# Levels of a chunked recurrence in 64x64 tiles of the array instead of 128x128

## The diff under test

X, XT and Y hold, for the first six block sizes, only the two diagonal blocks of 64 x 64 of each matrix, rows 0-63 and 64-127 as two halves of the partitions and 64 columns wide. Each product of levels one to five becomes two products of 64x64 tiles, at rows and columns 0-63 and 64-127 of the array. The sixth level makes only the block that couples the halves, and the solve takes the upper rows from a copy, `Xtop`. The first level is held in a tile of its own, `N0`, masked per half. The score products alternate between the row halves and the banks, with the half dense piece between their two rounds instead of behind them. In chunk 1 the products with the state take two heads at once. VectorE's norm of chunk 0 goes from between levels one to four of chunk 1 to behind the last level. GpSimd's work is unchanged.

```diff
-        X, XT = view(4096, CH, P), view(5120, CH, P)
-        Yl = view(6144, CH, P)
+        X, N0 = view(4096, CH, HF), view(4608, CH, HF)
+        XT, Xtop = view(5120, CH, HF), view(5632, CH, HF)
+        Yl = view(6144, CH, HF)
...
                     for half in range(2):
-                        for b, lhs, i in ((4, bT, 0), (5, bT, 1), (6, kT_c, 0), (7, kT_c, 1)):
-                            rows = slice(64 * i, 64 * i + 64)
+                        for b, lhs in ((4, bT), (6, kT_c)):
                             open_bank(b)
+                            open_bank(b + 1)
                             for j in range(2):
                                 q = 2 * half + j
-                                mm = pe.matmul(PS[:, b, 256 * j:256 * j + 256], lhs[rows, q, :],
-                                               krT[rows, q, :, :].rearrange("p a t -> p (a t)"),
-                                               start=True, stop=True)
-                            close_bank(b, mm)
-                    dense_piece(layer, rest[CHUNK_BLOCKS[c]], 1, tiles=(1,))
+                                for i, rows in enumerate(SIDES):
+                                    mm = pe.matmul(PS[:, b + i, 256 * j:256 * j + 256], lhs[rows, q, :],
+                                                   krT[rows, q, :, :].rearrange("p a t -> p (a t)"),
+                                                   start=True, stop=True)
+                                    if j:
+                                        close_bank(b + i, mm)
+                        if half == 0:
+                            dense_piece(layer, rest[CHUNK_BLOCKS[c]], 1, tiles=(1,))
...
                         for i in range(4):
-                            mm = pe.matmul(PS[:, b, i * P:(i + 1) * P], Nl[0][:, 4 * h + i, :], ident,
-                                           start=True, stop=True)
+                            for rows in SIDES:
+                                mm = pe.matmul(PS[rows, b, i * HF:(i + 1) * HF], N0[rows, 4 * h + i, :],
+                                               ident[rows, rows], start=True, stop=True)
...
                                 hh = 4 * h + i
-                                mm = pe.matmul(PS[:, b, i * P:(i + 1) * P], N[:, hh, :], X[:, hh, :],
-                                               start=True, stop=True)
+                                for rows in SIDES[0:1] if k == LEVELS - 1 else SIDES:
+                                    outs = SIDES[1] if k == LEVELS - 1 else rows
+                                    mm = pe.matmul(PS[outs, b, i * HF:(i + 1) * HF], N[rows, hh, outs], X[rows, hh, :],
+                                                   start=True, stop=True)
...
+                            if k == LEVELS - 1:
+                                b = 4 + 2 * h
                                 open_bank(b)
                                 for i in range(4):
                                     hh = 4 * h + i
-                                    l, r, side = (Yl, XT, 1) if which == "xt" else (XT, Yl, 0)
-                                    o = PS[:, b, i * HALF_COLS:(i + 1) * HALF_COLS]
-                                    mm = pe.matmul(o.rearrange("p (a r) -> p a r", r=2 ** k), l[:, hh, :],
-                                                   side_of(r[:, hh, :], k, side), start=True, stop=True)
+                                    mm = pe.matmul(PS[SIDES[0], b, i * HF:(i + 1) * HF], Yl[SIDES[1], hh, :],
+                                                   XT[SIDES[1], hh, :], start=True, stop=True)
+                                close_bank(b, mm)
+                                continue
+                            for b, l, r, side in ((5 + 2 * h, XT, Yl, 0), (4 + 2 * h, Yl, XT, 1)):
+                                open_bank(b)
+                                for i in range(4):
+                                    hh = 4 * h + i
+                                    for rows in SIDES:
+                                        o = PS[rows, b, i * SIDE_COLS:(i + 1) * SIDE_COLS]
+                                        mm = pe.matmul(o.rearrange("p (a r) -> p a r", r=2 ** k), l[rows, hh, :],
+                                                       side_of(r[rows, hh, :], k, side), start=True, stop=True)
...
-                        mm = pe.matmul(o, SCk[:, hh, 0, :], vh, start=True, stop=(c == 0))
-                        if c:
-                            mm = pe.matmul(o, krT[:, q, 0, :], state[:, q, 64 * (hh % 2):64 * (hh % 2) + 64],
-                                           start=False, stop=True)
+                        if c and hh % 2 == 0:
+                            pe.matmul(PS[:, 2, q * P:(q + 1) * P], krT[:, q, 0, :], state[:, q, :],
+                                      start=True, stop=False)
+                        mm = pe.matmul(o, SCk[:, hh, 0, :], vh, start=(c == 0), stop=(c == 0 or hh % 2 == 1))
...
-                    for hh in range(CH):
-                        mm = pe.matmul(PS[:, 3, hh * HD:(hh + 1) * HD], XT[:, hh, :], tmp[0][:, hh * HD:(hh + 1) * HD],
-                                       start=True, stop=True)
+                    for hh, cols in heads:
+                        pe.matmul(PS[lo_, 3, cols], Xtop[lo_, hh, :], tmp[0][lo_, cols], start=True, stop=True)
+                    for hh, cols in heads:
+                        mm = pe.matmul(PS[hi_, 3, cols], XT[:, hh, :], tmp[0][:, cols], start=True, stop=True)
...
-                                tt(Nl[0][:, 4 * half + i:4 * half + 4:2, :], pair[:, :, 0:P], first_level, ALU.mult)
+                                for rows, mask in zip(SIDES, first_level):
+                                    tt(N0[rows, 4 * half + i:4 * half + 4:2, :], pair[rows, :, rows], mask, ALU.mult)
...
-                        if c and k in (1, 2, 3, 4):
-                            group_norm(c - 1, (k,))
+                    if c:
+                        group_norm(c - 1, (1, 2, 3, 4))
```

More of the change, by code:

```diff
@@ L67 @@
 LEVELS = 7
+HF = 64
+SIDES = (slice(0, HF), slice(HF, 2 * HF))
 U0, V0, Q0, K0, VB0, R0, CK0, CV0, PCOLS = 0, 512, 1024, 1792, 2560, 3328, 3840, 4352, 4864
@@ L110, in constants @@
     parts["first"] = np.broadcast_to(4.0 - np.arange(4), (P, 4))
+    parts["ident_half"] = j % HF == np.arange(HF)[None, :]
     parts["token"] = j + np.array([[0, P]]) - S
@@ L376, in hybrid_moe_kernel @@
         xTl = hTl[:, 0:4, :].rearrange("p a (b n) -> p (a b) n", b=2)
-        HALF_COLS = P // 2
+        SIDE_COLS = HF // 2
         def side_of(v, k, side):
@@ L959, in _ @@
                             pe.wait_ge(xt_ready, g * 2 * LEVELS + 2 * (k - 1) + h + 1)
-                            for b, which in ((5 + 2 * h, "x"), (4 + 2 * h, "xt")):
-                                if which == "x" and k == LEVELS - 1:
-                                    continue
+                            if k == LEVELS - 1:
+                                b = 4 + 2 * h
                                 open_bank(b)
@@ L987, in _ @@
                     open_bank(3)
-                    for hh in range(CH):
-                        mm = pe.matmul(PS[:, 3, hh * HD:(hh + 1) * HD], XT[:, hh, :], tmp[0][:, hh * HD:(hh + 1) * HD],
-                                       start=True, stop=True)
+                    lo_, hi_ = SIDES
+                    heads = [(hh, slice(hh * HD, (hh + 1) * HD)) for hh in range(CH)]
+                    for hh, cols in heads:
+                        pe.matmul(PS[lo_, 3, cols], Xtop[lo_, hh, :], tmp[0][lo_, cols], start=True, stop=True)
+                    for hh, cols in heads:
+                        mm = pe.matmul(PS[hi_, 3, cols], XT[:, hh, :], tmp[0][:, cols], start=True, stop=True)
                     close_bank(3, mm)
@@ L997, in _ @@
                         o = PS[:, 4, hh * HD:(hh + 1) * HD]
-                        pe.matmul(o, SCb[:, hh, 1, :], tmp[1][:, hh * HD:(hh + 1) * HD], start=True, stop=False)
+                        if c and hh % 2 == 0:
+                            pe.matmul(PS[:, 4, q * P:(q + 1) * P], krT[:, q, 1, :], state[:, q, :],
+                                      start=True, stop=False)
+                        pe.matmul(o, SCb[:, hh, 1, :], tmp[1][:, hh * HD:(hh + 1) * HD], start=(c == 0), stop=False)
                         mm = pe.matmul(o, SCk[:, hh, 1, :], proj[:, c, CV0 + hh * HD:CV0 + (hh + 1) * HD],
[L1000 to L1003, removed]
+                                       start=False, stop=(c == 0 or hh % 2 == 1))
                     close_bank(4, mm)
@@ L1486, in _ @@
                     for k in range(1, LEVELS):
+                        rows = SIDES[1] if k == LEVELS - 1 else slice(0, P)
                         for h in range(2):
-                            evac(2 + h, Yl[:, 4 * h:4 * h + 4, :], signal=y_ready,
-                                 pat=(("p (h t) -> p h t",), dict(h=4)))
+                            take(2 + h)
+                            step(act.activation(Yl[rows, 4 * h:4 * h + 4, :],
```

(27 more changed lines are left out.)

## What the kernel has to compute

```python
def step(state, inp):
    r_t, w_t, k_t, v_t, kk_t, a_t = inp
    sa = jnp.einsum('bhvk,bhk->bhv', state, -kk_t)
    state = (state * w_t[:, :, None, :] + sa[..., None] * (kk_t * a_t)[:, :, None, :]
             + v_t[..., None] * k_t[:, :, None, :])
    return state, jnp.einsum('bhvk,bhk->bhv', state, r_t)
```

## The kernel as it stood

| | |
|---|---|
| time, median of 3 runs | 1493.9 us |
| lowest and highest | 1493.67 and 1498.08 us |
| the profiled execution, its own time | 1495.37 us |
| its span in the profile | 1493.6 us |
| granted clock of TensorE, mean | 0.986 |

### Profiler output for the unedited kernel

One profiled execution on the slowest core, in us unless ns is written; L12 is line 12 of the kernel. 1 busy time (PEld: TensorE's weight loads), 2 busy tenths in 40 slices (PEclk: granted clock), 3 DMA queues, 4 the chain that ended last, 5 costly groups with the idle time before them and its releaser, 6 DMA issues.

```text
span 1493.6 us, 20831 instructions
## 1 busy us (share of the span) xinstructions
PE 1420.9 (95%) x7212; PEld 1151.5 (77%) x7212; DVE 954.2 (64%) x1370; ACT 852.5 (57%) x1034; POOL 449.5 (30%) x198
## 2 busy tenths in 40 slices
PE   6999999999989999999899989999999899999997
PEld 5678989777867787878664779897778687878785
DVE  6284363432259999999771943534322699999997
ACT  5443213654457787877653432136544577878775
POOL 5456333636710000000072653336367100000000
PEclk9999999999999999999899999999999999999998
DMA  9326001423649999999633251014236599999993
GB/s 322 115 82 200 29 29 57 149 85 129 232 157 352 378 373 335 369 335 372 210 124 117 75 168 52 6 57 149 85 129 235 170 339 347 367 336 369 334 363 119
DMA packets 149186, 308.14 MB, mean 206 GB/s; under 512 B 15572, under 2 KB 20924, under 8 KB 148976
## 3 DMA queue, kind: packets, MB, share of 16 engines
q1 hardware_dynamic: 147408, 300.80, 57.4%
q0 software_dynamic: 1696, 6.29, 1.3%
HBM read 303.39 MB, written 3.67 MB: 206 GB/s over the span
## 4 chain that ended last, share of the span: by engine, by line
PE 81%; DVE 6%; ACT 4%; POOL 3%; issue 3%; DMA 1%; SPq 1%; PEldq 0%; DVEq 0%; ACTq 0%; PEld 0%
PE PS L1272 11%; PE PS L1274 11%; PE PS L1273 11%; PE PS L814 8%; PE PS L816 8%; PE PS L815 8%; PE PS L968 5%; POOL wl L716 3%; PE PS L954 3%; PE PS L775 2%; PE PS L851 2%; DMA ring<-in_w_in 1%; ACT wh L1398 1%; PE PS L930 1%; PE PS L1054 1%
## 5 line engine op out<-in xcount | busy, mean ns | idle before, releaser
L716 POOL TENSOR_TENSOR wl<-ring,wh 128x1024 fp32r<-128x1024 f32 x160 | 387.5, 2434 | 379.7 <-ACT wh L1398 379.4
L1398 ACT ACTIVATE wh<-ring 128x1024 fp32r<-128x1024 f32 x160 | 168.8, 1059 | 202.1 <-PE PS L816 175.1
L2141 DVE TENSOR_TENSOR wl<-proj,wh 128x1024 fp32r<-128x1024 f32 x192 | 228.3, 1221 | 33.6 <-ACT wh L1595 28.5
L814 PE MATMUL PS<-wh,hTh 128*128 128x512 f32 (+1 forms) x576 | 233.6, 406 | 11.0 <-ACTq L1320 6.3
L2141 DVE TENSOR_TENSOR wl<-ring,wh 128x1024 fp32r<-128x1024 f32 x192 | 231.2, 1222 | 19.8 <-ACT wh L1595 16.4
L1595 ACT ACTIVATE wh<-ring 128x1024 fp32r<-128x1024 f32 x192 | 202.3, 1061 | 66.1 <-PE PS L1274 66.1
L1595 ACT ACTIVATE wh<-proj 128x1024 fp32r<-128x1024 f32 x192 | 199.6, 1059 | 48.9 <-PE PS L1274 41.6
L816 PE MATMUL PS<-wh,hTl 128*128 128x512 f32 (+1 forms) x576 | 223.6, 388 | 0.0
L815 PE MATMUL PS<-wl,hTh 128*128 128x512 f32 (+1 forms) x576 | 223.4, 388 | 0.0
L1272 PE MATMUL PS<-wh,hTh 128*128 128x512 f32 x512 | 204.0, 398 | 3.4 <-DVE wl L2141 3.3
L1274 PE MATMUL PS<-wh,hTl 128*128 128x512 f32 x512 | 200.4, 391 | 0.0
(11 more groups left out here) (274 smaller groups left out, 2145.5 us busy)
## 6 DMA issues: line engine op xcount, KB each, us to landing
proj<-in_expert_w_up SPq DMA_DIRECT2D x56, 1024.0 KB, 7.2
ring<-in_expert_w_gate SPq DMA_DIRECT2D x48, 1024.0 KB, 7.4
ring<-in_expert_w_down SPq DMA_DIRECT2D x40, 1024.0 KB, 7.1
ring<-in_w_in SPq DMA_DIRECT2D x36, 1024.0 KB, 5.3
ring<-in_w_gate SPq DMA_DIRECT2D x24, 1024.0 KB, 5.1
proj<-in_expert_w_down SPq DMA_DIRECT2D x24, 1024.0 KB, 7.8
proj<-in_expert_w_gate SPq DMA_DIRECT2D x16, 1024.0 KB, 7.4
ring<-in_w_out SPq DMA_DIRECT2D x8, 1024.0 KB, 5.2
```

The lines of the kernel that those rows point to most:

```text
L716: pool.tensor_tensor(wl[:, p % HL, :], ring[:, slot, i * PIECE:(i + 1) * PIECE], wh[:, p % HL, :].bitcast(F32), ALU.subtract).then_inc(lo_ ...
L814: pe.matmul(out, xh, h_[:, i, :], start=(c == 0), stop=False)
L1398: act.activation(wh[:, p % HL, :], ring[:, slot, i * PIECE:(i + 1) * PIECE], ACT.Copy)\
L2141: return dve.tensor_tensor(pieces_of(wl[:, w, :], q), raw_piece(ex_, i, q), pieces_of(wh[:, w, :].bitcast(F32), q), ALU.subtract)
```

## On the chip

Run time went down by 3.8%.

The changed kernel takes 1439.32 us (median of 4 runs, 1437.55 to 1440.06), against 1494.09 us before. The ratio is 0.962, with a 95% interval of 0.960 to 0.964: 54.8 us less. The profiled execution took 1438.99 us, its span is 1437.2 us, and TensorE's mean granted clock is 0.986 as before.

What follows compares the result with a forecast made beforehand. TensorE was taken to set the pace where the change acts. Savings of 46, 6, 6 and 6 us made 64, less 4 us of waits 60, hence 1434 us; the prediction was 1438 us, between 1415 and 1486.

Steps and rivals of the forecast that it cites:

- TensorE sets the pace of the levels, by weight loads of 115 ns a pass: Old levels, chunk 1: 16 passes at L954 and 32 at L968 take 5.52 us, paced by weight loads, not streamed columns.
- A half-size pass has a pitch of 58 ns, and the two halves overlap: Levels: pitch about 58 ns, from loads of 137 against 191 ns; overlapping halves need 0.92 + 1.84 us of TensorE a level.
- A level lasts 3.1 to 3.3 us, five levels are worth 46 us, the sixth 6 us: Recurrence levels: 2.3 us less for each of five levels in four chunks; the sixth saves 1.5 us a chunk.
- The terms of dependency: Within a level: Y of four heads to ScalarE's copy 1.17 us, copy 0.60, subtraction 0.42, both on half the elements afterwards.
- The alternating score products give 6 us: Before the levels: score products, 233 ns a pass, alternate row halves while VectorE masks them in the meantime; 6 us saved.
- The transposes of the first level and the merged state products give 6 us, less 4 us of waits at the first level: Around the levels: both together save 6 us; waits at the first level take 4 us off the total.
- The place of the norm is worth nothing: Chunk 0's norm, moved behind the levels: VectorE runs it while TensorE has values, dense pieces and solve; 0 us.
- If a pass kept 115 ns whatever its size, about 1600 us: Levels, strongest way to slower: no overlap, 48 more passes in each of 20 levels cost 110 us; slower had chance 0.09.

## Afterwards

### Why the forecast was right in its total and wrong in some of its terms

The forecast was 1438 us and the kernel took 1439.3 us, 54.8 us less than before. The main cause is the six levels of the recurrence: between the two traces they shrank from 31.5 to 18.0 us in each of four chunks, 53.8 us of 56.4 us of span. They shrank because the two 64x64 tiles at opposite corners of the array run beside each other, each pass at half the pitch of a full one: at full clock a pair took 59 ns, a pass alone 59 ns, and a level lasted 3.15 us with 96 passes in two halves and 3.15 us with the 48 passes of one half.

- **TensorE sets the pace of the levels, by weight loads of 115 ns a pass.** Right. A level went from 48 passes in 5.52 us to 96 passes with a quarter of the weights and half of the columns in 3.15 us. The pitch followed the number of weight columns: 115 ns with 128, 59 ns with 64, the same with 64 or 128 weight rows and with 32 or 64 streamed columns.
- **A half-size pass has a pitch of 58 ns, and the two halves overlap.** Right: 59 ns for two passes, 29 ns each. The step to 58 ns was partly luck: it is half of 115 ns, but the loads it was drawn from, 137 ns for 64 columns and 191 ns for 128, have a ratio that would give 82 ns and a difference that would give 61 ns. A product with no partner, in the solve of the triangular system, takes 59 ns a pass at full clock too. Hence a second half costs nothing, and one after another the 96 passes would need 96 x 59 ns = 5.7 us, more than the old level. With the lower half's products left out of levels one to five, half of the passes, the one level that ran whole at full clock lasted 3.15 us, as with both halves. That kernel took 1491 us, not less than 1439, because the granted clock fell to 0.50, where a pass alone took 105 ns. With only the Y products queued half by half, at full clock, they took 42 ns a pass, a level 3.42 us, and the best execution 1445.6 us. So without the alternating order only a part of the overlap is found, and the alternating order brings the rest.
- **A level lasts 3.1 to 3.3 us, five levels are worth 46 us, the sixth 6 us.** Right: 3.15 us, 47.7 us and 6.1 us. The terms of dependency (half of Y, the copy of 0.38 us, the signals) were read rightly from the old chain; only the sum of them and the 64 XT passes counts, as the second half of Y hides behind the copy.
- **The alternating score products give 6 us.** Wrong in the mechanism, and put at twice what the traces show. At full clock the stage from scores to the first level stayed at 12.7 to 13.1 us in all chunks. VectorE's masks set it, with four small masks more than before, and behind the last of them comes GpSimd's mask of 2.0 us. The 2.9 us that the traces do show lie in one of the four chunks, where the old kernel ran at a granted clock of 0.66 in part of the stage. With the old order of the score products put back, and the half dense piece behind them, the kernel took 1446.4 us: again the two stages of layer 1 grew, by 4.4 us at clocks of 0.88 and 0.78, and none of layer 0. Behind them the levels took 2.5 us more in four chunks. So what the alternating order is worth, 7 us by the medians, is for the larger part that the clock stayed at 1.00, for which the forecast had no term.
- **The transposes of the first level and the merged state products give 6 us, less 4 us of waits at the first level.** Too high by 1.4 us net. The transposes became shorter and TensorE then waited 1.02 us for GpSimd. The values and solve gained 0.94 us in chunks 1 and lost 0.6 us in chunks 0, where the solve has 16 half-size products in place of 8: 0.6 us less in all. With GpSimd's first mask cut in two the first level began 0.7 us earlier and the second where it had been, and the time stayed at 1439.7 us: there is a second wait for GpSimd behind the first.
- **The place of the norm is worth nothing.** Right only against the old kernel, whose levels had room for it. In the new one it matters: with the norm put back between the levels the kernel took 1455.1 us, 15.7 us more. The forecast, which took VectorE's work at the length it had in the old trace, didn't ask what it would collide with. In levels of 3.15 us GpSimd's mask of 2.0 us runs for most of the time, and the norm's products with two SBUF inputs grew from 0.69 us to as much as 2.56 us. That made the levels of each chunk 1 longer by 2.9 us; another 3.1 us came behind them, at a mean granted clock of 0.79 and 0.78. Without this part of the change its gain would have been about 39 us.
- **If a pass kept 115 ns whatever its size, about 1600 us.** It didn't happen. The way down that was really near was another: a lower granted clock. Both an order half by half (1465.8 us by the median when all products of the levels had it, 1506 us at worst) and a half left out brought TensorE to 1.2 GHz inside the levels, and up to all of the gain went with it.

In short, the sum was 52 us for the levels, 6 for the scores and 2 for the rest, 60 us; the traces show 53.8, 2.9 and 0.6 us, and 0.9 us given back outside the branch, 56.4 us. The sum is 1434 us; the likeliest time had been put at 1438 us, 4 us above it, with no term for the difference. That the kernel came within 1.4 us of 1438 us is luck to that extent; the levels, the large term, were right by their working.

Why the clock fell when neighbours in the queue lay in the same half, or one half was idle, no run here tells apart; that it did inside the levels is seen in three kernels. The 52 us that leaving out one half cost are the clock's, as far as the one level at full clock shows: there it lasted the same 3.15 us, at half clock 5.1 to 5.2 us.

### What to carry to other kernels

When small matrices are paced by weight loads of the full array, two diagonal 64x64 tiles in turn give two products in the time of one; queue them alternating, pass by pass, and look at the granted clock of that stretch, not only at its duration. After such a gain read the other engines again: work that was hidden in the gaps of a 5.5 us period isn't hidden in one of 3.15 us, and an operation with two SBUF inputs on VectorE beside a busy GpSimd may take several times its usual time. A stage whose end is set by a mask on VectorE and another on GpSimd hardly gets shorter by faster products.

### What the runs showed of the hardware

- Float32 passes with 64x64 weights: 29 ns each in alternating halves, 42 ns half by half in groups of eight, 59 ns all in one half, at full clock; 59 and 105 ns for the last two at a granted clock of 0.5. The number of streamed columns, 32 or 64, made no difference. With 128 weight rows and 64 weight columns a pass took 59 ns too, with 128 weight columns 115 ns.
- The granted clock fell from 1.00 to 0.50 in the first level or at the start of the second, after dense pieces and transposes at full clock, in kernels that differ from the changed one only in the order or the number of passes; with only Y half by half it did so in two of four chunks. TensorE was busy for about 99% or more of the stretches at 0.5. In the changed kernel the levels ran at 1.00 in all four chunks.
- VectorE's product of 512 elements a partition with both inputs in SBUF took 0.69 us alone and 2.56 us when a GpSimd operation had begun before it; when VectorE began first, GpSimd's mask grew from 2.00 to 2.53 us. The changed kernel has such a collision of its own: VectorE's first copy into `Xtop` in each chunk took 1.39 us beside GpSimd and the second 0.28 us, without a wait of TensorE for it.
